# mLSTM's steps spread over more weight units, the context's squares one tile per step

## The diff under test

It alters `order` and where steps end. In layer 0 the old line `mix(D=7)` and in layer 1 `mix(D=7, E=2)` covered the first seven units; now two M steps stand in their last three, and seven in the following eight units where eight stood. A further `yield` stands between the forget gate's start (DVE `g1`, ACT `g2`, `g3`) and its use on DVE (`g4`). DVE writes the diagonals of chunk 0 at the end of the step before, those of chunk 1 at the end of chunk 0. The M steps around the last two silu units stand earlier by one. Q is eight steps with a square and an addition each, among the twelve units of layer 1, where it was one step behind the seventh unit. At the end of layer 1 a D and two Ns change places.

```diff
@@ -110,16 +110,16 @@
         order += ["0"] + (NORM if l else ["S", "S", "N", "H", "H"] + NORM[1:])
         feat("w_in", l, 3072, 4, "cp", "H1", l, 256)
         tokm("w_in", l, ((3584, 3840), (4352, 4360)), (3, 3, 2), "vcg", "H1", l, 2)
-        order += mix(D=7, E=2) if l else mix(D=7)
-        order += ["Q"] if l else ["K"]
+        order += mix(D=4, E=1) + mix(D=3, M=2, E=1) if l else mix(D=4) + mix(D=3, M=2)
+        order += [] if l else ["K"]
         feat("w_in", l, 2048, 4, "pj", "H1", l, 256, 12)
         tokm("w_in", l, ((3840, 4096), (2560, 2816)), (2, 2, 2, 2), "cobv", "H1", l, 2)
-        order += mix(D=8, M=8, E=1)
+        order += mix(D=8, M=7, E=1)
         feat("w_in", l, 2816, 2, "silu", "H1", l, 256, 16)
         order += mix(D=2, M=2, T=2)
         feat("w_in", l, 0, 8, "pj", "H1", l, 256, 0)
         tokm("w_in", l, ((1024, 1536),), (2, 2, 2, 2), "va", "H1", l, 2)
-        order += mix(D=12, M=14, T=15, E=7 if l else 6)
+        order += mix(D=12, M=15, T=15, E=7, Q=8) if l else mix(D=12, M=15, T=15, E=6)
 
         def heads(i):
 
@@ -140,9 +140,9 @@
         silu(1920, 11)
         order += ["D", "M", "D"] + heads(2)
         silu(4096, 18)
-        order += ["D", "M", "D", "A"]
+        order += ["D", "D", "M", "A"]
         silu(4224, 19)
-        order += ["D", "D", "M", "M"] + heads(3) + ["^"]
+        order += ["D", "D", "M"] + heads(3) + ["^"]
         if l == 0:
             def out1(i):
                 pairs("w_out", l, 4, 4, "o1", "Y1", l, 4, 256, i, 1)
@@ -170,7 +170,7 @@
     pairs("w_out", 1, 4, 4, "o1", "Y1", 1, 4, 256, 4, 1)
     order += ["D", "N", "D"] + heads(4) + ["A", "N"]
     pairs("w_out", 1, 4, 4, "o1", "Y1", 1, 4, 256, 6, 1)
-    order += ["D", "N", "N", "D", "N", "N"]
+    order += ["D", "N", "N", "N", "N", "D"]
     first = hidden(0, 0, "1", 0, 2)
     ctx(2)
     order += ["D", "D"] + heads(5) + ["A", "D", "D"]
@@ -706,7 +706,7 @@
         def mlstm():
             P = PS[3]
             for l in range(DEPTH):
-                for _ in range(5):
+                for _ in range(6):
                     yield
                 q.wait_ge(*vm.at("g4", l))
                 mm(P[:, 0:8], TRI, MA[:, 16:24])
@@ -1077,7 +1077,7 @@
             q.wait_ge(d_x2, 16)
             for i in range(8):
                 square(3, i, (C_,))
-            yield
+                yield
 
         def norm():
             for j, s in NORMS:
@@ -1466,6 +1467,14 @@
             yield
 
         def mlstm():
+            def diagonals(l, c):
+                q.wait_ge(*vm.at("rr", l))
+                if c:
+                    q.wait_ge(*pm.at("pv", l, 0))
+                for h in range(4):
+                    y = ts(MI[:, 0, 128 * h:128 * h + 128], IDN, RR[:, c, h:h + 1], None, ALU.mult, None)
+                y.then_inc(*vm.inc("d", l, c))
+
             P = PS[3]
             for l in range(DEPTH):
                 for i in range(4):
@@ -1496,14 +1506,9 @@
                 e.tensor_copy(BL, P[:, 8:12]).then_inc(*vm.inc("b2", l))
                 q.wait_ge(*vm.at("b1", l))
                 tt(RR, I_, BB, ALU.subtract).then_inc(*vm.inc("rr", l))
+                diagonals(l, 0)
                 yield
                 for c in range(2):
-                    q.wait_ge(*vm.at("rr", l))
-                    if c:
-                        q.wait_ge(*pm.at("pv", l, 0))
-                    for h in range(4):
-                        y = ts(MI[:, 0, 128 * h:128 * h + 128], IDN, RR[:, c, h:h + 1], None, ALU.mult, None)
-                    y.then_inc(*vm.inc("d", l, c))
                     yield
                     M1 = MJ[:, 0, :]
                     q.wait_ge(*pm.at("bc", l, c))
@@ -1579,6 +1584,8 @@
                         y = stt(HC[:, 256 * c + 64 * h:256 * c + 64 * h + 64], NUM[:, h, 0:64], DN[:, c, h:h + 1],
                                 CO[:, c, 64 * h:64 * h + 64], ALU.mult, ALU.mult)
                     y.then_inc(*vm.inc("hc", l, c))
+                    if c == 0:
+                        diagonals(l, 1)
                     yield
                 hc = lambda g: HC[:, 64 * g:64 * g + 64]
                 yield from head_norm(1, vm, l, hc, hc, vm.at("hc", l, 1))
@@ -1891,9 +1898,10 @@
                 yield
 
         def ctx():
-            for i in range(1, 6):
-                add(3, i, (C_,))
-            yield
+            for i in range(8):
+                if 1 <= i < 6:
+                    add(3, i, (C_,))
+                yield
 
         def norm():
             q.wait_ge(*vk.at("one"))
@@ -1913,7 +1921,7 @@
 
         def mlstm():
             for l in range(DEPTH):
-                for _ in range(27):
+                for _ in range(28):
                     yield
                 q.wait_ge(*vm.at("var", l))
                 tt(HN[:, 1, 72:80], HN[:, 1, 64:72], MHALF[:, 0:8], ALU.pow).then_inc(*gm.inc("pow", l))
```

## The program it belongs to

```python
def hybrid_layer(x, norm_w, w_in, conv_w, conv_b, gate_bias, ret_norm_w, mlstm_norm_w, w_out):
    h = rmsnorm(x, norm_w)
    proj = jnp.matmul(h, w_in)
    (aq, ak, av, ag, bq, bk, bv, bg, cq, ck, cv, co, cg, ci, cf) = jnp.split(proj, cuts, axis=-1)
    ya = moba_attention(...) * jax.nn.silu(ag)
    yb = head_norm(retention(...), ret_norm_w) * jax.nn.silu(bg)
    qk = jax.nn.silu(causal_dwconv(jnp.concatenate([cq, ck], axis=-1), conv_w, conv_b))
    yc = mlstm(q, k, cv, i_pre, f_pre)        # b = cumsum(log_sigmoid(f_pre)) in each chunk
    yc = head_norm(yc * jax.nn.sigmoid(co), mlstm_norm_w) * jax.nn.silu(cg)
    return x + jnp.matmul(jnp.concatenate([ya, yb, yc], axis=-1), w_out)
```

## Baseline

| | before |
|---|---|
| median of 3 runs | 2378.61 us |
| profiled execution, its own time | 2378.87 us |
| its span in the profile | 2377.1 us |
| PE busy | 2289.9 us (96%) |
| DVE busy | 1590.3 us (67%) |
| ACT busy | 887.6 us (37%) |
| POOL busy | 241.5 us (10%) |
| mean granted TensorE clock | 0.985 of full speed |

### Profiler output for the unedited kernel

The page is one execution under the profiler, slowest core; times in us unless marked ns, Lnnn a source line. Parts: engine busy times, 40 slices in busy tenths (PEclk is TensorE's granted clock), DMA queues, the critical chain, the costliest instruction groups (busy, mean ns, idle before and its releaser), DMA issues.

```text
span 2377.1 us, 33029 instructions
## 1 busy us (share of the span) xinstructions
PE 2289.9 (96%) x13198; PEld 1951.3 (82%) x13198; DVE 1590.3 (67%) x2898; ACT 887.6 (37%) x1507; POOL 241.5 (10%) x321
## 2 busy tenths in 40 slices
PE   6988989999999999999999999999999999998998
PEld 6878878988888777777888888888888898798998
DVE  5787886888877547875589866654333356876665
ACT  4444445422223444533322222332222234644443
POOL 1001012000102200012111111200000030021001
PEclk9999999999999999999999999999999999999999
DMA  7534534665643321222256565423222233254553
GB/s 264 168 126 159 169 126 143 217 217 174 221 172 123 116 69 65 67 84 98 91 195 240 201 212 205 140 80 107 93 94 98 93 111 105 98 170 141 188 184 119
DMA packets 97657, 341.31 MB, mean 144 GB/s; under 512 B 11312, under 2 KB 13488, under 8 KB 97120
## 3 DMA queue, kind: packets, MB, share of 16 engines
q1 hardware_dynamic: 74144, 254.46, 31.5%
q0 software_dynamic: 23360, 84.74, 11.0%
HBM read 338.11 MB, written 2.48 MB: 143 GB/s over the span
## 4 chain that ended last, share of the span: by engine, by line
PE 77%; DVE 13%; issue 4%; ACT 4%; POOL 1%; DMA 1%; POOLq 0%; DVEq 0%; ACTq 0%
PE PS L595 76%; DVE WL L1268 3%; ACT WH L965 1%; PE PS L916 1%; DVE NT L1277 1%; DVE HL L1277 1%; DVE JK L1278 1%; DVE AR L1278 1%; POOL ACC L1860 1%; ACT P L966 1%; DVE PJB L1277 1%; DVE CV L1277 1%; DMA RAW<-in_wst 0%; DVE P L1272 0%; POOL SS L1860 0%
## 5 line engine op out<-in xcount | busy, mean ns | idle before, releaser
L965 ACT ACTIVATE WH<-RAW 128x1024 fp32r<-128x1024 f32 (+3 forms) x498 | 511.5, 1028 | 977.3 <-PE PS L595 973.7
L595 PE MATMUL PS<-HH,WH 128*128 128x512 f32 (+1 forms) x2240 | 777.8, 347 | 11.1 <-DVE HL L1277 6.1
L595 PE MATMUL PS<-HL,WH 128*128 128x512 f32 (+1 forms) x2240 | 768.3, 343 | 0.0
L595 PE MATMUL PS<-HH,WL 128*128 128x512 f32 (+1 forms) x2240 | 768.1, 343 | 0.0
L1268 DVE TENSOR_TENSOR WL<-RAW,WH 128x1024 fp32r<-128x1024 f32 (+3 forms) x498 | 589.1, 1184 | 118.5 <-ACT WH L965 117.3
L595 PEld LDWEIGHTS PS<-HH,WH 128*128 128x128 f32 x2240 | 426.4, 190 | 74.4 <-DVE HL L1277 9.2
L595 PEld LDWEIGHTS PS<-HH,WL 128*128 128x128 f32 x2240 | 427.0, 191 | 52.5
L595 PEld LDWEIGHTS PS<-HL,WH 128*128 128x128 f32 x2240 | 427.3, 191 | 51.2
L595 PE MATMUL PS<-GH,WH 128*128 128x512 f32 (+1 forms) x776 | 271.2, 350 | 0.0
L595 PE MATMUL PS<-GL,WH 128*128 128x512 f32 (+1 forms) x776 | 270.2, 348 | 0.0
L595 PE MATMUL PS<-GH,WL 128*128 128x512 f32 (+1 forms) x776 | 270.1, 348 | 0.0
(11 more groups left out here) (220 smaller groups left out, 2791.6 us busy)
## 6 DMA issues: line engine op xcount, KB each, us to landing
RAW<-in_wst SPq DMA_DIRECT2D x436, 512.0 KB, 3.5
AR<-in_w_adaT POOLq DMA_DIRECT2D x144, 512.0 KB, 3.8
RAW<-in_wst SPq DMA_DIRECT2D x48, 384.0 KB, 3.0
BM<-rpb_rows POOLq DMA_DIRECT2D x48, 64.0 KB, 3.0
CB<-in_cc POOLq DMA_DIRECT2D x2, 1024.0 KB, 11.3
RAW<-in_wst SPq DMA_DIRECT2D x8, 256.0 KB, 2.7
RAW<-in_wst SPq DMA_DIRECT2D x4, 396.0 KB, 3.0
rpb_rows<-in_rpb POOLq DMA_DIRECT2D x2, 697.5 KB, 11.8
```

The costliest lines, as they stand in the source:

```text
L595: return e.matmul(o, l, r, start=start, stop=stop)
L965: return e.activation(o, i, f, bias=bias, scale=scale)
```

## Timing with the edit

| | before | after |
|---|---|---|
| median | 2378.61 us (7 runs, 2376.19 to 2384.71) | 2370.56 us (7 runs, 2367.83 to 2372.86) |
| profiled execution, its own time | 2378.87 us | 2372.86 us |
| its span | 2377.1 us | 2371.1 us |

The account below looks back on a forecast made before the run. PE, which everything feeds, was taken to bound the kernel, idling for single late operands. Gains 5 + 3 + 4 + 1 + 3 = 16 us, less 3 us, left 13 us: 2378.6 - 13 = 2365.6 us, between 2357 and 2374.

Parts of the forecast that it names:

- The forget gate: PE's cumulative sum waits for DVE's MA twice, 5.9 us; a step between start and use removes 5 us.
- The squares: Context's squares in one block delay ACT's weight cast, PE idles 3.09 us; spread over eight steps this goes whole, 3 us.
- mLSTM's end: PE's last transposes wait for DVE's TM, 8.4 us in two layers; only half counted, 4 us gained.
- Thinner convolution: Convolution on DVE delays the low parts, as in a 0.85 us wait; thinner spreading gives 1 us.
- reappearing gaps: Convolution tiles share DVE with three small units' low parts, squares share ACT with retention and mLSTM; 3 us taken off.
- The clock: Behind the gaps, granted clock 0.83 over 10 us and 0.91 over 20 us loses 1.7 and 1.8 us; 3 us back.
- only the place of work changes: On all engines: nothing is added to any engine but the place of its work; no time of its own.

## Afterwards

### Why the prediction was right in direction and range, and a third of the forecast gain was missing

Forecast were 2365.6 us, between 2357 and 2374; measured 2370.56 us, a gain of 8 to 9 us for 13. The main cause of the gain is that small results which TensorE needs no longer stand right behind long work of another kind: the forget gate's start now comes ahead of a modulation step, since the convolution before it begins earlier, and its 5.9 us of waits fell to 0.9 us; a wait of 3.09 us behind the context's squares and one of 1.93 us for the diagonals are gone.

With the convolution put back in its old units the kernel took 2378.35 us, ratio 0.9993 to the kernel before, 7.6 us more than the whole change (0.9961). Not all of that is the convolution's: there the extra step between the gate's start and use made the gate later, and nine mLSTM steps stood in eight units. With convolution and extra step both as before it took 2373.55 us, ratio 0.998: 4.5 us more than the whole change, so this pair is worth about half of the gain and all other parts together the rest. With the diagonals alone put back it took 2376.17 us, ratio 0.9988, 6.4 us more; with the squares alone, ratio 0.9973, 2.9 us more. These prices add up to more than the whole gain. Why is not shown; a part of it may be chance, as 456 us into the span, behind all that the change moves, the trace with the diagonals back is 3.5 us behind the changed kernel's, and the one with the squares back 4.2 us.

Below, weight units are counted from 0 in the order in which TensorE multiplies them; 43 is the first of layer 1, 82 the first of block 2.

- *The forget gate: 5 us, by the extra step between its start and its use.* The wait fell from 5.9 to 0.9 us, just 5.0 us. The cause named for it, the extra step, was wrong. With the extra step alone taken out the wait stayed at 0.9 us and the ratio was 0.9969 (0.9956 to 0.9982), no clear difference. With the step kept and the convolution late the wait was 7.6 us. What helps is that the gate starts ahead of a modulation step (ACT 1.9 us, DVE 2.3 us) that stood ahead of it before; in layer 0 its start moved from 58.65 to 52.15 us, as these rows of DVE show, two before and two after:

```profile
56.44 2.29 DVE L1277 SCALAR_TENSOR_TENSOR CB<-AR,CB 128x2048 f32<-128x2048 f32 x1 [0.52 <-ACT AR L965]
58.65 0.16 DVE L1277 SCALAR_TENSOR_TENSOR MA<-MA 128x8 f32<-128x8 f32 x1
...
52.15 0.16 DVE L1278 SCALAR_TENSOR_TENSOR MA<-MA 128x8 f32<-128x8 f32 x1
...
58.66 2.29 DVE L1278 SCALAR_TENSOR_TENSOR CB<-AR,CB 128x2048 f32<-128x2048 f32 x1 [2.19 <-ACT AR L965]
```

The early convolution is what brought the gate ahead here, and it isn't the only way. With the convolution late, but layer 1's gate ahead of its 1.22 us modulation product, TensorE waited 1.10 us for that gate and took 28.9 us from unit 49 to 57, against 29.1 us after and 33.8 us before. The same order in layer 0, with the longer modulation step between the gate's start and its use, gave a wait of 5.57 us. A late convolution with the modulation step behind the gate's use was not run, so it stays open whether the convolution's early place is needed at all. The extra step on DVE holds the gate's second half behind a low part that itself waits 2.84 us for ACT's cast, so it comes 4.1 us behind the first half, before 2.05 us.
- *The squares: the 3.1 us wait goes whole.* It did. With the block alone put back TensorE waited 4.23 us in that place; the ratio was 0.9973, 2.9 us more, with overlapping intervals.
- *mLSTM's end: half of 8.4 us, so 4 us.* This term was mis-sized, and its sign is doubtful. The wait for TM, the output product on DVE, went from 8.4 to 6.9 us, and around the two ends TensorE gained 0.5 us (unit 34 to 39) and 0.8 us (77 to 82). In layer 0 the last transposes waited 4.19 us before and 3.47 us after: the first transposes come a unit sooner, but the product on DVE that the last ones wait for still stands behind the low part and the silu product that follow the next unit's cast. Ahead of the end the same move costs: DVE now does mLSTM's last chunk ahead of a retention product that TensorE needs, and TensorE's waits for that product went from 0.6 to 3.8 us in the two layers. Its lead shrank there by 1.3 us in layer 0 (unit 23 to 34) and 1.9 us in layer 1 (66 to 77). In layer 0 this wait, of 1.3 to 1.6 us, stands in the changed kernel and in all seven that have one or two parts of it put back or altered, and not in the one before, so neither the convolution, the extra step, the squares nor the diagonals makes it. What is left is the mLSTM steps that stand earlier by one. This is read from the traces; no run had the end alone.
- *Thinner convolution: 1 us; reappearing gaps: 3 us taken off.* Here the sum failed most in size. In the three small units the two convolution tiles cost TensorE 2.3 us in layer 0 and 5.4 us in layer 1, 7.7 us together. In layer 1 a modulation step of two 1.22 us products stands between a tile and the next low part; with that step alone moved ahead of the small units the wait fell from 2.92 to 0.85 us. The convolution more than pays it back: in the kernels without the extra step, the early place gains 3.1 us from unit 6 to 15 and 2.4 us from 49 to 57, small units and all.
- *The clock: 3 us back.* In layer 0 the granted clock of 60 to 70 us rose from 0.83 to 1.00. In layer 1 a new gap put 210 to 220 us at 0.77, and the matmuls of the unit there took 5.5 us against 3.1 us. But that cost nothing: with the diagonals put back the same wait of 2.92 us was followed by full clock, and from unit 49 to 53 TensorE took 16.5 us in both, as at full clock it waited 0.93 and 0.92 us for the next two low parts instead. The forecast took the granted clock of 0.83 over 10 us as 1.7 us lost; here a stretch of half clock was lost time only as far as the next operand was there. How much came back by the clock in all is not shown: over the whole span it is 0.985 before and 0.986 after. The Trainium skill, page "TensorE: Matmul & The Clock Gate", section "The HAM clock gate", says that the clock has only two levels, 1.2 and 2.4 GHz; the matmuls of 256 columns agree, 0.21 us apart behind the gap and 0.12 us elsewhere.
- *Left out: the diagonals.* The forecast said that only the place of work changes and gave this place no price. Before, TensorE waited 1.93 us for them once; with the other parts in and these back, four times, 5.0 us. It also left out the norm steps at layer 1's end, which now follow one another: a wait of 1.96 us for a low part of the normalised input at 366.07 us became 0.29 us, and TensorE gained 2.4 us there (unit 82 to 84) in the profiled executions. In the seven other kernels, which all have this part, it gained 1.0 to 3.4 us there. That part had no run of its own.

The errors were 7.7 us of new waits in the small units against 3, and 1.3 us at the two ends, less 3.2 us of lead lost ahead of them, against 4. They were partly paid by the diagonals, the norm steps and what the early gate gave beyond its own wait. So 13 us became 8 to 9 us; how much of the rest each of these paid is read from single traces and not shown by timed runs.

### What to carry to other kernels

In a kernel whose engines each run a fixed list, ask of every moved step what stands ahead of it on its engine after the move: here a modulation step of up to 2.6 us ahead of a small result decided more than the work's own length. An extra step between start and use gave nothing where the engine between them waited for the same producer anyway (7.6 us of waits with it, 5.9 us without it); starting the whole chain earlier did (0.9 us). Before counting a stretch of slow clock as a loss, see whether the next operand was late anyway. Price each hunk of a change by itself, also those that look like tidying.

### What the runs showed of the hardware

The switch of ScalarE's tables between Exp and Ln took 1.28 us, with about 0.02 us on either side, and where a tanh followed it took another 1.28 us back. In the kernel before:

```profile
58.84 0.21 ACT L965 ACTIVATE MA<-MA 128x8 f32<-128x8 f32 x1 [1.49 <-DVE MA L1277]
...
59.07 1.28 ACT L965 ACT_TABLE_LOAD   x1
60.37 0.30 ACT L965 ACTIVATE MA<-MA,ONE 128x8 f32<-128x8 f32 x1
```

The Trainium skill, page "ScalarE: Activation LUTs", section "What ACT_TABLE_LOAD costs", gives 1283 ns for the load, and the trace agrees; it adds about 1380 ns of drain, and the trace doesn't show that: the load started 0.02 us behind Exp's end. The measurement decides, so a switch costs 1.3 us here.

Executions of one kernel spread by more than the small prices here: 10 runs of the kernel with the squares back lay between 2369.66 and 2378.41 us. The starts of the same unit in two traces told parts of 1 to 3 us where the timed ratios did not.
